# A decoder step on one core: three resident expert sets, a reordered attention-convolution mixer, and retention values first

### Which function is being tuned?

```python
# layer 0: differential attention and a causal convolution share one input and one output projection
q, k, v, a, g = split(x @ w_in, [512, 1024, 1536, 2048])     # 4 heads x 2 maps x 64, values 4 x 128, conv 512 channels
q, k = rotate(q), rotate(k)                                  # sample requests also attend 2 cached pages of 128 keys each
p = softmax(mask(q @ k.T / 8)); w = p[map 0] - lam * p[map 1]
att = rms_norm(w @ v, subln_g) * (1 - lam_init)
u = a * sigmoid(g)                                           # sample: 30 earlier inputs from state_conv
c = silu(layer_norm(depthwise_causal_conv31(concat(conv_buf, u)) + cb))
mix = concat(att, c) @ w_out
x = layer_norm(alpha * x + mix);  x = layer_norm(alpha * x + moe(x))
# layer 1: retention, 4 heads, keys 256, values 512 per head, chunks of 128, decays per head
sc = (q @ k.T) * d_intra; o = sc @ v + (q * q_dec) @ s; s = s * c_dec + (k * k_dec).T @ v
mix = (silu(g) * head_norm(o)) @ w_out
x = layer_norm(alpha * x + mix);  x = layer_norm(alpha * x + moe(x))
# moe: 16 experts, 2 for each token; y += gate * ((silu(x @ wg[e]) * (x @ wu[e])) @ wd[e])
```

### What does the change do?

It does four things. The expert weights get a third set of three blocks, in the upper part of the scratch memory, with separate semaphores for gate and up and for down; the layout of the scratch memory is split into a lower and an upper part for it. The convolution of the sample moves from GpSimd to VectorE, whose taps go channel block by channel block from the first gated block on. The attention loop becomes batched blocks (all heads of a query tile at once), values and keys are loaded at separate points, and the output projection of the prompt tiles goes ahead of the sample attention's last steps. In layer 1, head 0's value projection follows each tile's norm, the first five retention states are asked for after the experts of layer 0, and the weight ring begins one block later.

```diff
-        SCR = 21184
+        LOW, SETS = 8896, 3
+        SCR = LOW + 3 * 4096
...
+        def e_slot(s):
+            return ring[:, s, :] if s < RING else scratch[:, LOW + (s - RING) * 4096:LOW + (s - RING + 1) * 4096]
...
-        for l, (count, first) in enumerate(((7, 5), (16, 2))):
+        for l, (count, first) in enumerate(((7, 5), (16, 3))):
...
+            def first_experts(l):
+                for s in ((0, 1, 2, 6, 7, 8, 3, 4, 5), (1, 2, 6, 7, 8, 0, 3, 4, 5))[l]:
+                    if s < RING:
+                        await_full(sp, last_in_slot[l][s])
+                    if l == 0 and s == A_OUT:
+                        sp.wait_ge(S["u_out"], 16 * 9)
+                    if s == RING:
+                        if l == 0:
+                            await_full(sp, ("cT", 2))
+                            await_full(sp, ("aoT", 1))
+                        else:
+                            for i in range(S0_RING):
+                                sp.wait_ge(s0_out[i], 16 * len(range(i, H * DEC_B, S0_RING)))
+                            sp.wait_ge(S["S2_out"], 16 * H)
+                            await_full(sp, ("oT", H - 1, 3))
+                    ask(l, s // 3, s % 3, expert_at(s // 3))
...
             def experts(l):
-                expert_loads(l, 0, first=True)
+                first_experts(l)
                 sp.wait_ge(S["plan_ready"], l + 1)
-                with sp.Fori(1, N_EXP // 2) as i:
-                    expert_loads(l, i * 2)
+                gate_up_loads(l, 0, SETS, 1)
+                with sp.Fori(1, N_EXP // SETS) as i:
+                    for r in range(SETS):
+                        gate_up_loads(l, (r + 1) % SETS, i * SETS + (r + 1), i + (r + 1) // SETS)
+                        down_load(l, r, i * SETS + r, i)
+                down_load(l, 0, N_EXP - 1, N_EXP // SETS)
...
-            for j in range(CONV_W):
-                pool.tensor_tensor(taps[j % 2], us[:, :, :, j:j + DEC_T], weight[:, :, :, :, j].broadcast_to([P, CC, DEC_B, DEC_T]), ALU.mult).then_inc(S["conv_step_s"], 1)
-                pool.wait_ge(S["conv_step_s"], 2 * j + 1)
-                other = weight[:, :, :, :, CONV_W].broadcast_to([P, CC, DEC_B, DEC_T]) if j == 0 else sums_s
-                pool.tensor_tensor(sums_s, taps[j % 2], other, ALU.add).then_inc(S["conv_step_s"], 1)
-                if j:
-                    pool.wait_ge(S["conv_step_s"], 2 * j + 2)
...
-            pool.wait_ge(S["x_done"], 3)
+            experts_pool(pool, 0)
+            for t in range(3):
+                pool.wait_ge(S[f"yy_in{t}"], 32)
+            set_landed(pool, 0, 2)
             for j in range(S0_RING):
                 load_state(j)
-            experts_pool(pool, 0)
...
+            gated(0)
...
-            for j in range(CONV_W):
-                for c in range(CC):
-                    ext, out = up[:, c, j:j + N_PROMPT], acc[:, c, 0:N_PROMPT]
-                    if j == 0:
-                        ins = dve.tensor_scalar(out, ext, cwT[:, c, 0:1], cwT[:, c, CONV_W:CONV_W + 1], ALU.mult, ALU.add)
-                    else:
-                        dve.wait_ge(S["conv_step"], n - CC + 1)
-                        ins = dve.scalar_tensor_tensor(out, ext, cwT[:, c, j:j + 1], out, ALU.mult, ALU.add)
-                    ins.then_inc(S["conv_step"], 1)
-                    n += 1
+            for c in range(CC):
+                sums_s = acc[:, c, N_PROMPT:].rearrange("p (b t) -> p b t", b=DEC_B)
+                for j in range(CONV_W):
+                    if (c, j) in GATE_AT:
+                        gated(GATE_AT.index((c, j)) + 1)
+                    for ext, out in ((up[:, c, j:j + N_PROMPT], acc[:, c, 0:N_PROMPT]), (us[:, c, :, j:j + DEC_T], sums_s)):
+                        if j == 0:
+                            ins = dve.tensor_scalar(out, ext, cwT[:, c, 0:1], cwT[:, c, CONV_W:CONV_W + 1], ALU.mult, ALU.add)
+                        else:
+                            dve.wait_ge(S["conv_step"], n - 1)
+                            ins = dve.scalar_tensor_tensor(out, ext, cwT[:, c, j:j + 1], out, ALU.mult, ALU.add)
+                        ins.then_inc(S["conv_step"], 1)
+                        n += 1
...
-            for n, name in enumerate(("a", "g")):
-                w_arrived(pe, 0, n)
-                for c in range(CC):
-                    ins = feature_major((name, c), w_block(0, n), c * P)
...
+            for c in range(CC):
+                for n, name in enumerate(("a", "g")):
+                    w_arrived(pe, 0, n)
+                    ins = feature_major((name, c), w_block(0, n), c * P)
...
-            for it in range(9):
...
+            scores_of(0)
+            turn_keys(0)
+            scores_of(1)
+            scores_sample(0)
+            turn_keys(1)
+            turn_w(0)
+            values_of(0)
+            scores_sample(1)
+            values_sample(0)
+            turn_keys(2)
+            turn_w(1)
+            values_of(1)
+            scores_sample(2)
+            values_sample(1)
+            turn_keys(3)
+            scores_sample(3)
+            values_sample(2)
+            values_sample(3)
             for i in range(2):
                 pe.wait_ge(S["att_done"], i + 1)
...
-                split_sum(("out0", n, 2), mixT, lambda k: w[:, k, :], KD)
+            pe.wait_ge(S["ao_done"], 1)
...
+            for n in range(2):
+                split_sum(("out0", n, 2), mixT, lambda k: w_block(0, 5 + n)[:, k, :], KD)
             experts_pe(pe, 0, turn_x)
...
+            def first_values(t):
+                w_arrived(pe, 1, 1)
                 for i in range(2):
                     await_read(pe, ("xT1", t, i))
+                if t < 2:
+                    values_of(0, t)
+                else:
+                    sample_values(0)
+
+            turn_x(("xT1",), 3, after=first_values)
...
-                split_sum(("v", h, 2), xT, lambda k: w_block(1, 3 * h + 1)[:, k, :], KD)
-                values(0)
                 if h:
+                    sample_values(h)
+                    values_of(h, 0)
                     turn_out(h - 1)
```

More of the change, by code:

```diff
@@ L286, in plan_mixer_a @@
[L286 to L295, removed]
+            for n, name in enumerate([("xT0", t, i) for t in range(3) for i in range(2)] + [("cw",), ("st", 0), ("st", 1)]
+                                     + [(name, c) for c in range(CC) for name in "ag"]):
+                plan(name, n % 8)
@@ new lines, in plan_mixer_a, with keys @@
+            for n, name in enumerate([("qkv", n, t) for t in range(2) for n in range(2)] + [("qkv", "qk", 2), ("qkv", 2, 0), ("qkv", 2, 1)]):
+                plan(name, 1 + n)
+            for n, name in enumerate([("qkT", n, t) for t in range(3) for n in range(2)] + [("qkv", 2, 2), ("uo", 0), ("uo", 1)]
+                                     + [("cvt", t) for t in range(3)]):
+                plan(name, n % 8)
+            def keys(g, banks):
+                for i, b in enumerate(banks):
+                    plan(("kpT", g, i), b)
@@ new lines, in plan_mixer_a @@
+            for q in range(2):
+                plan(("S", 0, q), 4 + q)
+            keys(0, (6, 7, 6, 7))
+            for q in range(4):
+                plan(("S", 1, q), q)
+            plan(("SS", 0), 6)
+            keys(1, (7, 4, 5, 7))
+            plan(("wT", 0, 0), 4)
+            plan(("O", 0), 5)
+            plan(("SS", 1), 7)
+            plan(("wTs", 0), 6)
+            plan(("AO", 0), 0)
+            keys(2, (1, 2, 3, 1))
+            plan(("wT", 1, 0), 4)
+            plan(("wT", 1, 1), 6)
@@ new lines, in chunks_until, with gate_up_loads @@
+            def chunks_until(n):
+                return sp.value_load(done_i[0:1, bass.ds(n, 1)], min_val=1, max_val=MAX_CHUNKS + 2)
+            def gate_up_loads(l, some, e, nth):
+                expert = sp.value_load(list_i[0:1, bass.ds(e, 1)], min_val=0, max_val=N_EXP - 1)
+                chunks = chunks_until(e - SETS)
+                sp.wait_ge(gu_landed[l][some], nth * 32)
+                sp.wait_ge(L[l]["gu_full"], chunks)
+                for j in range(2):
+                    ask(l, some, j, expert)
@@ L599, in _ @@
             experts(1)
-            for s in range(RING):
-                sp.wait_ge(e_landed[1][s], 16 * N_EXP // 2)
+            for some in range(SETS):
+                set_landed(sp, 1, some)
             sp.wait_ge(S["stored"], 16 * 3)
@@ L894, in _ @@
             act.activation(lam2, rr, ACT.Exp).then_inc(S["lam_exp"], 1)
+            for i in range(2):
+                await_full(act, ("st", i))
+                act.activation(us[:, :, 4 * i:4 * i + 4, 0:HIST],
+                               bank(("st", i))[:, 0:480].rearrange("p (c b w) -> p c b w", c=CC, b=4), ACT.Copy).then_inc(read(("st", i)), 1)
             for c in range(CC):
@@ new lines, in turned_ws @@
+            def turned_ws(g):
+                await_full(act, ("wTs", g))
```

(159 more changed lines are left out.)

592 lines of the change are left out of this document (266 added, 326 removed).

### What does the profiler show before the change?

The page is one execution under the profiler, slowest core; times in us unless marked ns, Lnnn a source line. Parts: engine busy times, 40 slices in busy tenths (PEclk is TensorE's granted clock), DMA queues, the critical chain, the costliest instruction groups (busy, mean ns, idle before and its releaser), DMA issues.

```text
span 1361.8 us, 13556 instructions
## 1 busy us (share of the span) xinstructions
PE 1076.8 (79%) x4580; PEld 513.6 (38%) x4581; DVE 432.8 (32%) x865; ACT 188.0 (14%) x380; POOL 196.1 (14%) x316
## 2 busy tenths in 40 slices
PE   5995665954977697956999999988991897779790
PEld 4642433442322232314465554634451332223230
DVE  0399544262111111125253434323135111111116
ACT  1011323011111111110111211101010111111110
POOL 1296010012100001000120303020002110001000
PEclk8997666966988899986999999988995898889895
DMA  9601362162999998985392937554322589999953
GB/s 341 257 1 45 124 241 98 62 250 69 379 379 388 372 381 358 401 292 175 106 317 71 305 143 252 196 185 170 120 101 109 216 358 395 384 395 373 402 213 120
DMA packets 81930, 324.96 MB, mean 239 GB/s; under 512 B 8679, under 2 KB 17575, under 8 KB 73557
## 3 DMA queue, kind: packets, MB, share of 16 engines
q1 hardware_dynamic: 59469, 259.69, 49.2%
q0 software_dynamic: 16800, 47.96, 10.2%
q10 hardware_dynamic: 5616, 16.71, 3.5%
HBM read 301.04 MB, written 35.23 MB: 247 GB/s over the span
## 4 chain that ended last, share of the span: by engine, by line
PE 58%; DMA 21%; DVE 14%; issue 3%; SPq 1%; ACT 1%; POOL 1%; ACTq 0%; POOLq 0%; DVEq 0%
DMA ring<-in_w_e_up_dram 15%; PE ps L1607 15%; PE ps L1692 12%; PE ps L1631 6%; DVE scratch L1341 6%; PE ps L2012 4%; PE ps L1912 3%; PE ps L1730 2%; PE ps L1876 2%; DMA scratch<-in_state_ret_dram 2%; DMA ring<-in_w_in_a_dram 1%; DMA out_ret_sample_dram<-scratch 1%; PE ps L1934 1%; PE ps L1923 1%; PE ps L1592 1%
## 5 line engine op out<-in xcount | busy, mean ns | idle before, releaser
L1607 PE MATMUL ps<-ring,scratch 128*64 128x512 f32 x1216 | 292.4, 636 | 84.4 <-DMA ring<-in_w_e_up_dram 78.1
L1607 PEld LDWEIGHTS ps<-ring,scratch 128*64 128x64 f32 x1216 | 100.1, 146 | 248.2 <-issue 247.4
L1692 PE MATMUL ps<-xT,ring 128*128 128x320 f32 x640 | 181.7, 444 | 4.0 <-DMA ring<-in_w_in_a_dram 3.2
L1248 DVE SCALAR_TENSOR_TENSOR scratch<-scratch,ps 64x512 f32<-64x512 f32 x38 | 28.4, 747 | 390.0 <-ACT scratch L823 390.0
L1692 PEld LDWEIGHTS ps<-xT,ring 128*128 128x128 f32 x640 | 123.4, 195 | 62.9 <-issue 16.5
L1631 PE MATMUL ps<-ring,scratch 128*64 128x512 f32 x608 | 138.2, 595 | 2.4 <-ACT scratch L827 2.4
L1341 DVE SCALAR_TENSOR_TENSOR scratch<-scratch 128x256 f32<-128x256 f32 x120 | 75.6, 707 | 0.0
L1631 PEld LDWEIGHTS ps<-ring,scratch 128*64 128x64 f32 x608 | 44.9, 137 | 78.3 <-issue 76.4
L823 ACT ACTIVATE scratch<-ps 64x512 f32<-64x512 f32 x38 | 22.4, 591 | 351.0 <-PE ps L1607 351.0
L1497 DVE SCALAR_TENSOR_TENSOR scratch<-scratch,ps 128x512 f32<-128x512 f32 x64 | 44.0, 687 | 73.0 <-PE ps L1934 65.9
L649 POOL DMA_INDIRECT y_rows<-scratch x20 | 20.2, 1011 | 267.2 <-DVE scratch L1254 267.2
(11 more groups left out here) (323 smaller groups left out, 1030.5 us busy)
## 6 DMA issues: line engine op xcount, KB each, us to landing
ring<-in_w_e_gate_dram SPq DMA_DIRECT2D x32, 2048.0 KB, 12.1
ring<-in_w_e_up_dram SPq DMA_DIRECT2D x32, 2048.0 KB, 17.2
ring<-in_w_e_down_dram SPq DMA_DIRECT2D x32, 2048.0 KB, 10.0
scratch<-in_state_ret_dram POOLq DMA_DIRECT2D x32, 512.0 KB, 6.6
ring<-in_w_in_c_dram SPq DMA_DIRECT2D x8, 2048.0 KB, 14.5
out_ret_sample_dram<-scratch POOLq DMA_DIRECT2D x32, 512.0 KB, 6.5
ring<-in_w_in_a_dram SPq DMA_DIRECT2D x5, 2048.0 KB, 21.6
ring<-in_w_in_c_dram SPq DMA_DIRECT2D x8, 1024.0 KB, 7.8
```

The lines of the kernel that those rows point to most:

```text
L1248: dve.scalar_tensor_tensor(hid[HALF[hf], :], sg[HALF[hf], :], tabf[HALF[hf], bass.ds(i, 1), 2], ps[HALF[hf], B_GU + hf, :], ALU.mult, ALU. ...
L1607: ins = pe.matmul(ps[HALF[hf if j else 1 - hf], B_GU + hf, :], xgT[:, k, HALF[hf]], ring[:, slot + j, k * D_FF:(k + 1) * D_FF], start=k == ...
L1692: ins = pe.matmul(bank(j)[:, 0:TOK], w[:, k, k0:k0 + P], xT[:, k, :], start=k == 0, stop=k == KD - 1)
```

### How long did it take before?

| what | value |
|---|---|
| time, median of 3 runs | 1361.93 us (1360.56 to 1363.7) |
| profiled execution, its own time | 1363.6 us |
| its span in the trace | 1361.8 us |
| busy: PE, DVE, ACT, POOL | 1076.8, 432.8, 188.0, 196.1 us |
| granted TensorE clock, mean | 0.873 |
| read from and written to HBM | 301.04 MB, 35.23 MB |
| 100 to 150 us: PE, DVE busy, PE clock | 28.95, 45.77 us, 0.80 |
| 150 to 240 us: PE, DVE, ACT busy | 57.08, 39.71, 27.16 us |
| 320 to 600 us (experts of layer 0): PE busy, DMA share | 232.52 us, 0.90 |
| 600 to 640 us: PE busy, PE clock | 16.20 us, 0.62 |
| 1040 to 1362 us (experts of layer 1): PE busy, DMA share | 230.94 us, 0.76 |

### What was expected?

No engine was taken to bound the whole span; three stages had different limits. 1362 - 34 (experts) - 42 (first mixer) - 8 (retention) = 1278 us, with a little for new waits 1282, range 1250 to 1318.

### Faster or slower?

New time over old: 0.9167, so faster.

The kernel after the change takes 1248.25 us (median of 4 runs, 1245.62 to 1250.19) against 1361.24 us of the kernel before beside it: ratio 0.9167, 95% interval 0.9144 to 0.919. The forecast was 1282 us, range 1250 to 1318. The profiled execution took 1247.16 us, its span in the trace is 1245.2 us; TensorE was busy for 1047.4 us (84%), mean granted clock 0.914.

What follows compares the result with a forecast made beforehand.

Steps and rivals of the forecast that it cites:

- 42 us for the mixer: First mixer: an earlier convolution start, 15 us, and batched attention with the prompt's projection passing ahead, 25 to 30 us, together 42 us.
- 34 for the experts: Expert stages: thirteen loads instead of fourteen remain behind the start, 17 us less in each layer, 34 in all.
- 8 for the retention: Retention: the value product and its two neighbours fill gaps between the norms of three tiles, 8 us less.
- the old pace of 17.3 us an expert: Expert stages: 34.6 us from one product after a wait to the next, for two experts, 17.3 us each.
- the head start: Expert stages: with three sets resident, one expert more is on chip before the first product, 17 us in each layer.
- 20.94 us of an up load: Expert stages: TensorE was said to wait 20.94 us on the up matrix, then work on two experts.
- 20 were forecast: First mixer: VectorE's convolution starts some 20 us sooner, behind the first gated channel block.
- attention would start near 125 us instead of 142: First mixer: TensorE's projections run to about 125 us, so attention starts then instead of at 142, 15 us gained.
- The rival reading: First mixer, from a follow-up's forecast: freeing VectorE from GpSimd's work ends the convolution sooner; late taps cost at most 6 us.
- 707 ns a tap: First mixer: the prompt's taps on VectorE take 707 ns each beside GpSimd's sample convolution.
- 25 to 30 were forecast: First mixer's attention: batching and letting the prompt's output projection pass ahead take 25 to 30 of about 95 us.
- the third term: Retention: value products moved into the gaps between the norms of three tiles, 8 us less.

### Why the prediction had the right sign and the wrong size

The kernel went from 1361 to 1248 us, and two stages made nearly all of it: the first mixer, up to the first norm, became 63.0 us shorter, and the two expert stages 31.2 and 28.6 us. The forecast was 1282 us with 42 us for the mixer, 34 for the experts and 8 for the retention. The first two were right in their mechanism as far as it went and too small, by 25.8 and 21.0 us; the third had the wrong sign and hid 14.4 us of that. The main causes of the outcome: expert weights stream from a longer stock and with earlier requests, so that TensorE waits 13.3 us for them in layer 0 instead of 39.0; the convolution starts 27.8 us earlier, worth 24.0 us; and the attention behind it, batched, is 37.8 us shorter.

**Experts (forecast 34 us, measured 59.8).** The forecast counted one load less behind the first product, 17 us in each layer, at the old pace of 17.3 us an expert. That is the head start only. With three sets the queue may also ask for a load one expert earlier all along, and that was left out. Both parts were taken away one at a time. With three sets but each load asked for only as late as two sets allow, the kernel took 1278.9 us: 30.6 us of the gain gone, and between 275 and 310 us the DMA engines moved 173 GB/s where the kernel after moved 338. What it kept with the head start and the new order, 15.8 and 14.1 us in the two expert stages, is close to the forecast's 17: that term was sized about right, and the other was missing. With the third set's first load held until the first product had ended, the kernel took 1266.0 us: 17.8 us gone. The two losses make 48 of the 60 us; the remaining 12 stay with either part alone, or belong to the new order in which gate and up of the next expert are asked for ahead of down of this one, which was not tried by itself.

The wait that paid for it is TensorE's for weights: 39.0 us in the experts of layer 0 before, 13.3 after. The forecast read the 20.94 us of an up load as such a wait; it is the load's way from request to landing, and the longest of TensorE's ten waits was 9.4 us. TensorE is now busy for 224.9 of the 241.6 us from the first to the last product of layer 0, where it was 230.5 of 272.8.

The forecast kept the old pace for all loads that remained. That pace was not what the DMA engines could do. Windows of 35 us of the kernel before between 340 and 585 us show 368 to 391 GB/s at a DMA share of 0.91 to 0.98, but shorter ones show stretches at full rate and, between them, dry spots in which the queue has next to nothing to move (window, length, busy us of each engine, clock, DMA share, GB/s; the last line is SyncE's waits from 324 to 560 us for the down product, L1631):

```profile
351.00:381.00 30.00, 29.69 (x148) 11.43 (x146) 4.97 (x7) 4.80 (x9) 2.44 (x4) 1.00 1.01 415
381.00:386.00 5.00, 4.25 (x24) 1.56 (x22) 0.73 (x2) 0.86 (x2) 0.37 (x2) 1.00 0.44 144
386.00:416.00 30.00, 22.92 (x100) 8.77 (x98) 2.87 (x4) 2.75 (x5) 3.46 (x6) 0.83 1.02 423
SPq L525 <- PE ps L1631: 170.4, 13, 19.8
```

In the old order an expert's down load waits for the down product two experts back, and gate and up of the next expert stand behind it in the same queue. So the up load asked for at 368.31 us landed at 384.5, and the next requests came only at 383.61 and 385.57 us, behind a down product that ended at 383.4. Seven such spots of 3 to 5 us, with 95 to 244 GB/s, lie between 340 and 585 us; between them the engines moved 399 to 423 GB/s. The kernel after shows no dry spot from 310 to 485 us, 413 to 423 GB/s in every window. A mean share of 0.95 looked like full engines and hid the spots.

The Trainium skill's page "HBM Reference" (Specifications (TRN2)) puts a core that streams alone at about 425 GB/s, bounded by its 16 DMA engines. The trace agrees with 420 to 424.

What closed the dry spots is only in part settled. With the late request and the new order one was left between 305 and 470 us (265 GB/s from 431 to 436), and the loss lay at the start, with 24 GB/s from 265 to 282 us and 200 from 282 to 305: there the early request is what fills the queue. Behind it the new order or the third set did it; neither was tried alone.

**First mixer (forecast 42 us, measured 63.0).** The length of the convolution was right: 124 pairs of a prompt and a sample tap at 0.62 us are 77 us, and it took 79.7 us with the gates between them (31.95 to 111.7). It began 27.8 us sooner (31.95 instead of 59.70), where 20 were forecast. The step that was mis-sized is the next: attention would start near 125 us instead of 142 because TensorE's projections run that long, put at 15 us. In the kernel before the projections themselves ended at 114.6 us; what filled the time to 125 us was the turning of queries and keys, which waited for GpSimd's rotations (4.8 us in the trace's waits), and these stood behind GpSimd's sample convolution. With that gone TensorE has no such wait. The convolution ends at 111.7 us, 26.5 us sooner than 138.2, and TensorE's last projection at 114.2. So TensorE's projections do set the start of the attention, as forecast, but 11 us sooner than forecast: VectorE waits 2.46 us for them, and the chain of waits runs over TensorE's products from 20.2 to 114.2 us.

```profile
107.14 7.08 PE L1867 MATMUL ps<-ring,xT 128*64 128x512 f32 x16
114.43 0.49 DVE L1450 COPY xT<-scratch 128x256 f32<-128x256 f32 x2 [2.46 <-PE ps L1867]
```

TensorE's first step on the convolution's result starts at 115.0 us instead of 138.3, 23.3 us sooner. The early start of the taps is what moved the convolution's end: with the taps held until all four channel blocks were gated, still all on VectorE, the convolution ended at 134.5 us and the kernel took 1272.3 us, 24.0 us more.

The rival reading, that VectorE became faster because GpSimd left its side, does not carry the gain. The forecast's 707 ns a tap is the mean over all 120 of durations that overlap. On the clock the first 86 taps before took 62.1 us, 0.72 us each, and the last 34, from 124.7 us on, 0.40 us each; GpSimd's convolution and rotations had ended at 120.5. But with all taps on VectorE and held until the four blocks were gated, both groups' taps together took 77.0 us on VectorE, as long as the prompt's alone beside GpSimd (78.5 us): the saving went into the sample's taps. The Trainium skill's "GPSIMD Engine Reference" (Specifications) says that GpSimd shares its SBUF interfaces with VectorE and that VectorE's instructions with two SBUF inputs contend for them. These taps have two, and the trace's 0.72 and 0.40 us agree.

The attention itself, from the end of the convolution to the output projection, went from 103.8 to 66.0 us (2.5 us of these are the last projection): 37.8 us, where 25 to 30 were forecast. Windows of the kernel before and after (PE, PE weight loads, DVE, ACT, POOL busy us; clock, DMA share, GB/s):

```profile
138.00:242.00 104.00, 66.74 (x452) 42.94 (x453) 47.49 (x120) 35.61 (x107) 6.50 (x24) 0.65 0.41 152
```

```profile
112.00:178.00 66.00, 49.45 (x459) 32.99 (x458) 39.54 (x87) 32.86 (x96) 9.31 (x36) 0.87 0.53 179
```

About the same number of products leaves TensorE idle for 16.6 us instead of 37.3, and takes 49.5 us instead of 66.7, as the granted clock is 0.87 of full speed in the mean instead of 0.65 (busy time times clock is 43 us in both). The forecast priced the round trips alone; the busy time that shrank with the clock was left out. Of the 37.8 us, letting the prompt's projection pass ahead of the sample's attention is worth about 6 us: with it held the kernel took 1254.1 us. The late taps did not change the length of the attention (65.0 us in that run). That the rest, some 32 us, is the batching and the clock that follows it is read from the traces; no run undid the batching by itself.

**Retention (forecast 8 us less, measured 6.4 us more).** The claim was that the three value products fill the gaps between the norms of the tiles. They do not fit: two prompt products of 8.98 and 7.10 us, a sample product of 3.65 us and the turns between them run until 547.9 us, where with the values behind the query and key products TensorE starts these 22.4 us after the sum of the expert rows begins; with the values first it is 35.8 us. The 13.4 us are not given back in full: the products had stood where queries and keys are rotated (TensorE is idle for 2.08 and 1.40 us there now) and between the sample's state pairs (idle spots of 2.36 and 1.65 us). With the values behind, it has no idle spot in that stretch. Between the pairs the chain of waits now passes through a state's way out and the next one's way in:

```profile
587.01 3.28 DMA out_ret_sample_dram<-scratch
590.58 4.21 DMA scratch<-in_state_ret_dram
```

In the first head of the kernel before and of the one with the values behind, no state transfer stands in the chain. With head 0's values put back behind the query and key products alone, the kernel took 1240.9 us, 7.3 us less than with the change (ratio 0.9134, 0.9109 to 0.9159, against 0.9167, 0.9144 to 0.919), and the retention was 8.3 us shorter in the trace. The later load of the first states stayed as it was in that run, and its retention, 330.7 us, is no longer than the 332.5 us before; so the late load by itself is not the cost.

The bound of the range failed for the same reason as its centre: two large terms were sized by one part of their mechanism each, both too low. That the time came within 2 us of the range is luck: without the third term's miss of 14.4 us the other way it would lie further below.

### What carries over to other kernels?

A further buffer gives two things that are to be priced separately: a head start before the stage, and a request that can go out one step earlier in every step of it. Before a mean rate is taken for the rate of the memory, look at short windows: here one request that waited held up the requests behind it in its queue, and the engines ran dry. Before work is moved into a gap, add up the moved work with its waits and look what it had been hiding where it stood: a product on the critical engine that covers another engine's latency is not free to move. And the start of a long serial piece is worth as much as its speed; here four small blocks in turn let it begin 27.8 us sooner, of which 23.3 reached TensorE, whose projections then ended 2.5 us behind the convolution.

### What did the runs show of the hardware?

Two numbers were not expected. A mean of 368 to 391 GB/s at a DMA share of 0.91 to 0.98 was not the speed of the 2 MB weight loads: between spots of 3 to 5 us in which the queue had nothing to move they ran at 399 to 423 GB/s, and without these spots at 420 to 424. And where the third set's 6 MB of weights were asked for just ahead of the gather of the first expert rows, that gather grew in the chain from 3.46 to 7.14 us: loads that are early enough to be harmless for the experts can still cost the small transfers that stand ahead of them.
